# A sparse-attention stage: the products with the values queued behind the third group's transposes

**Profile.** One profiled execution on the slowest core, in us unless ns is written; L12 is line 12 of the kernel. 1 busy time (PEld: TensorE's weight loads), 2 busy tenths in 40 slices (PEclk: granted clock), 3 DMA queues, 4 the chain that ended last, 5 costly groups with the idle time before them and its releaser, 6 DMA issues. The chain is left out here.

```text
span 2731.8 us, 39113 instructions
## 1 busy us (share of the span) xinstructions
PE 2415.3 (88%) x13225; PEld 1822.1 (67%) x13225; DVE 1491.8 (55%) x2343; ACT 1150.8 (42%) x1717; POOL 274.1 (10%) x280
## 2 busy tenths in 40 slices
PE   8995499999997999978999788849999999999928
PEld 3441299999536888864456454548888889889813
DVE  3004755555434444223013774359899989989942
ACT  6103222322202444111100565048888888888810
POOL 0002623434000000000000000110000000000020
PEclk9996699999989999989999899869999999999969
DMA  3210000000202222231223000069999999999831
GB/s 143 70 53 0 0 1 0 0 0 0 116 0 71 98 97 95 94 137 54 76 80 123 32 1 1 31 257 358 342 354 365 345 354 368 344 354 367 309 146 62
DMA packets 97884, 389.20 MB, mean 142 GB/s; under 512 B 11488, under 2 KB 12000, under 8 KB 93664
## 3 DMA queue, kind: packets, MB, share of 16 engines
q1 hardware_dynamic: 91904, 367.95, 36.7%
q0 software_dynamic: 5920, 20.46, 2.0%
HBM read 374.20 MB, written 12.07 MB: 141 GB/s over the span
## 5 line engine op out<-in xcount | busy, mean ns | idle before, releaser
L2011 DVE TENSOR_TENSOR moe_lo<-moe_raw,moe_hi 128x1024 fp32r<-128x1024 f32 x506 | 605.5, 1222 | 85.8 <-ACT moe_hi L1965 84.0
L1965 ACT ACTIVATE moe_hi<-moe_raw 128x1024 fp32r<-128x1024 f32 x506 | 532.6, 1059 | 126.4 <-PE bank L1956 64.5
L1938 PE MATMUL bank<-moe_hi,moe_gh 128*128 128x256 f32 x1320 | 376.3, 285 | 23.9 <-DVE moe_h L2020 16.1
L1939 PE MATMUL bank<-moe_lo,moe_gh 128*128 128x256 f32 x1320 | 371.8, 282 | 0.0
L1940 PE MATMUL bank<-moe_hi,moe_gl 128*128 128x256 f32 x1320 | 371.5, 281 | 0.0
L1938 PEld LDWEIGHTS bank<-moe_hi,moe_gh 128*128 128x128 f32 x1320 | 249.6, 189 | 30.7 <-DVE moe_h L2020 21.9
L1939 PEld LDWEIGHTS bank<-moe_lo,moe_gh 128*128 128x128 f32 x1320 | 249.7, 189 | 0.6
L1940 PEld LDWEIGHTS bank<-moe_hi,moe_gl 128*128 128x128 f32 x1320 | 249.8, 189 | 0.0
L1000 DVE TENSOR_TENSOR ffn_lo<-ffn_raw,ffn_hi 128x1024 fp32r<-128x1024 f32 x66 | 80.9, 1226 | 205.5 <-ACT ffn_hi L971 205.5
L461 PE MATMUL bank<-slot_a 128*128 128x128 f32 (+1 forms) x1216 | 161.7, 278 | 0.0
L971 ACT ACTIVATE ffn_hi<-ffn_raw 128x1024 fp32r<-128x1024 f32 x66 | 70.0, 1061 | 192.6 <-PE bank L947 103.6
(11 more groups left out here) (331 smaller groups left out, 4175.7 us busy)
## 6 DMA issues: line engine op xcount, KB each, us to landing
moe_raw<-in_m_up SPq DMA_DIRECT2D x341, 512.0 KB, 5.9
moe_raw<-in_m_down SPq DMA_DIRECT2D x165, 512.0 KB, 6.3
ffn_raw<-in_w_up SPq DMA_DIRECT2D x44, 512.0 KB, 3.5
slot_a<-in_w_rkv SPq DMA_DIRECT2D x6, 2048.0 KB, 8.2
ffn_raw<-in_w_down SPq DMA_DIRECT2D x22, 512.0 KB, 3.5
rows_y<-moe_y POOLq DMA_DIRECT2D x15, 512.0 KB, 6.7
slot_b<-in_w_kv SPq DMA_DIRECT2D x6, 1024.0 KB, 4.9
slot_a<-in_w_o_a SPq DMA_DIRECT2D x2, 2048.0 KB, 10.8
```

Of the source, the lines that this page charges most:

```text
L1938: pe.matmul(out, gh[:, cols], wh[:, w], start=first, stop=False)
L1939: pe.matmul(out, gh[:, cols], wl[:, w], start=False, stop=False)
L1965: act.activation(hi[u % RING][:, :], raw[u % RING][:, :], ACT.Copy).then_inc(s["hi"], 1)
L2011: dve.tensor_tensor(lo[u % RING][:, :], raw[u % RING][:, :], f32(hi[u % RING][:, :]), ALU.subtract).then_inc(s["lo"], 1)
```

**Timings so far.**

| what | value |
|---|---|
| time, median of 3 runs (lowest to highest) | 2734.26 us (2729.88 to 2734.72) |
| the profiled execution, its time and its span | 2733.46 us, 2731.8 us |
| busy over the span: PE, DVE, ACT | 2415.3, 1491.8, 1150.8 us |
| attention: first scores at, last product with the values starts at | 1514.7 us, 1688.5 us |
| L1455 (transposes), 128x128, from `arena_b` and from `slot_b` | 160 of 292 ns and 160 of 290 ns |
| L1467 (values), 512, 384, 256, 128 columns | 64 each, of 618, 486, 379, 273 ns |

**Computes.**

```python
def attend_chunk(args):
    c, q_c, qr_c, g_c = args
    ...
    s = jnp.einsum('bgrqd,bgnd->bgrqn', q_c, k_cmp) * scale
    p_cmp = masked_softmax(s, cmp_end[None, :] <= t[:, None])
    o_cmp = jnp.einsum('bgrqn,bgnd->bgrqd', p_cmp.astype(v_cmp.dtype), v_cmp)
    ...
    s = jnp.einsum('bgrqd,bgqkd->bgrqk', qr_c, k_sel) * scale
    p = masked_softmax(s, (key_pos <= t[None, None, :, None])[:, :, None])
    o_slc = jnp.einsum('bgrqk,bgqkd->bgrqd', p.astype(v_sel.dtype), v_sel)
    ...
    s = jnp.einsum('bgrqd,bgkd->bgrqk', qr_c, kw) * scale
    p = masked_softmax(s, wmask)
    o_win = jnp.einsum('bgrqk,bgkd->bgrqd', p.astype(vw.dtype), vw)
    o = g_c[..., 0:1] * o_cmp + g_c[..., 1:2] * o_slc + g_c[..., 2:3] * o_win
    return o.astype(h.dtype)
```

**Patch.** In the loop over the units on TensorE, the calls of `values(u - 1)` and `compressed_values((u - 3) // 2)` are moved from behind `turn(u, 1)` to the end of the unit's period, behind `turn(u, 2)`. No other engine's queue is changed, and no semaphore's counts or waits.

```diff
                 if more:
                     scores(u + 1, 2)
                 turn(u, 1)
-                if u:
-                    values(u - 1)
-                if u >= 3 and u % 2 == 1:
-                    compressed_values((u - 3) // 2)
                 if u in turn_at:
                     turn_compressed(u, turn_at[u])
                 if u in first_at:
...
                     scores(u + 2, 0)
                 if u not in first_at:
                     turn(u, 2)
+                if u:
+                    values(u - 1)
+                if u >= 3 and u % 2 == 1:
+                    compressed_values((u - 3) // 2)
             values(U - 1)
             compressed_values(KT - 1)
```

**Estimate beforehand.** TensorE was taken to bound the stage, with only its waits changing. Ordinary units (+1 us), units 2, 7 and 14 (+0.9 each) and unit 5 (-0.6) summed to about +3 us: 2737 us, range 2730 to 2743.

**After the run.** Run time stayed within half a per cent, down by 0.15%.

Over 20 runs of each, the kernel after took 2731.15 us (median; 2725.78 to 2732.33) and the kernel before 2734.55 us (2729.88 to 2739.62). The ratio is 0.9985 with a 95% interval of 0.9979 to 0.9992: 3.4 us less, a small but real gain, where a small loss was forecast. The profiled execution of after took 2730.78 us, its span is 2729.1 us (before: 2731.8). Busy times hardly moved: PE 2412.8 us, DVE 1490.8, ACT 1153.2.

A forecast was written before the change was run, and what follows sets the result against it.

The forecast's parts named there:

- minus 0.6 us for unit 5: In unit 5 the compressed scores serve as cover, so its waits were to go: minus 0.6 us.
- The old waits: TensorE's two waits per period for ScalarE's copies, 0.36 us before the first group's transposes and 0.26 before the second's, together 0.62.
- TensorE's work stays the same, what can change is its idle time: On TensorE throughout the stage: its work was taken as unchanged at full granted clock, busy 10.32 of 11 us, only idle time changing.
- The new wait of 0.7 us ahead of the third group's transposes: Between second and third groups' transposes only the next scores remain: 2.7 us of cover against ScalarE's 3.43, about 0.7 us wait.
- Plus 0.1 us in each of nine ordinary units: In some nine ordinary units a new wait of about 0.7 us replaces the old 0.62, 1 us in all.
- Unit 2, plus 0.9 us forecast: In unit 2 the compressed transposes directly follow the second group's and wait about 1.5 us for its copy, against 0.62.
- Unit 7 was forecast alike: In unit 7 the compressed transposes wait about 1.5 us for the second group's copy, against 0.62: plus 0.9 us.
- Unit 14, plus 0.9 us forecast: Unit 14 has no next scores between the second and third groups' transposes: plus 0.9 us.
- The end, forecast as even: The last unit was to gain the cover of one copy and pay for one; no net size given.
- The way to the other side: VectorE, given scores 2.3 us earlier, stops holding TensorE: half a microsecond in 16 units, 2726 us; over 0.2% faster: 0.12.

**Why the prediction was wrong.**

Forecast was 2737 us, a loss of 0.1%; measured was a gain of 0.15% (2731.15 us against 2734.55). The main cause of the gain is in one unit of sixteen, unit 5, which holds the compressed scores of the second half, and there it is in the main TensorE's clock. Before, the clock fell to half among those 64 short products and stayed there for 6.8 us, which cost 3.1 us of TensorE's time; two waits of 1.2 us together fell away too. The unit took 16.68 us before and 12.43 after, 4.25 of the 5.1 us that the stage gained in the traces.

That the gain sits in this unit is shown by runs. With the values moved in unit 5 alone the whole kernel took 0.9983 of before (0.9973 to 0.9994), the gain of the whole change; with them moved in all units but unit 5 it took 1.0001 (0.9991 to 1.0011). With the compressed scores put ahead of the values in unit 5, and nothing moved behind the third group's transposes, unit 5 took 12.46 us at full clock and the kernel 0.9989 (0.9980 to 0.9998) of before. So it is the order around those short products that counts, or the moment at which it brings them, and not a move behind the third group's transposes. The share of the clock within the unit is read from the durations of the same products in one trace of each kernel.

The forecast of the waits failed by itself, too. Without its minus 0.6 us for unit 5 it stood at about plus 3.6 us, 1.0013 of before. The kernel that moved the values in all the other units, with the slow clock of unit 5 kept, took 1.0001 (0.9991 to 1.0011), and its stage was 0.9 us shorter in the trace. The old waits had been counted too low, as the points below show.

Point by point:

- "TensorE's work stays the same, what can change is its idle time": this is the step that failed. The work in instructions was the same, its time was not. The share of the clock had been read in an ordinary stretch, where it was full, and taken for the whole stage. A window over unit 5 of before shows a granted clock of 0.51 for 6.5 us, with the engine busy all the time, and the same products, transposes and scores there took 3.1 us less at full clock.
- "Unit 5 loses its waits, minus 0.6 us": minus 4.25, of which 3.1 are the clock and 1.2 two waits, 0.26 and 0.95 us.
- The new wait of 0.7 us ahead of the third group's transposes, in the place of the old ones: it came, with 0.73 us, for the reason given, the copy of the second group that ScalarE ends 0.14 us earlier.
- "Plus 0.1 us in each of nine ordinary units": minus 0.13 on average over units 8 to 13. The old waits had been read in one unit, 0.36 and 0.26 us. That is the kind with an odd number; the units between them had 0.36 and 0.74, since there ScalarE copied a finished output out first (0.58 us from 1616.34 on, in unit 8) and came 0.5 us later to the copy of the transposes that TensorE waited for. So the old price was 0.62 and 1.10 in turn, not 0.62, and the second kind gained 0.38 us where 0.1 was to be lost.
- Unit 2, plus 0.9 us forecast: plus 0.60. The trace has a wait of 0.99 us ahead of the compressed transposes, on the copy of the second group, as argued. Unit 7 was forecast alike and came out 0.43 us shorter: it has such a wait too, 1.32 us, but before, 3.4 us of the unit passed at half clock, and after, none did. In the kernel with all units but unit 5 moved, where unit 7 had its 3.4 us at half clock as before, it came out 0.64 us longer (12.85 against 12.21).
- Unit 14, plus 0.9 us forecast: minus 0.37. Its new wait is there, 1.59 us, but a wait of 1.20 us ahead of the next first group went with it, which the forecast had left out.
- The end, forecast as even: plus 1.16 us, with 3.4 us at half clock in the last unit, which cost 1.5. This is a part that the gain gave back. With unit 5 alone moved the last unit had 6.8 us at half clock and took 13.75 us against 10.76 before. Of the eight traces, all four with the full clock in unit 5 have the half clock in the last unit. Of the four with the half clock in unit 5, three have the full clock at the end, and one, with the compressed values alone moved behind, has the half clock in both places (10.2 and 6.8 us). So a fall avoided in the middle came with one at the end each time, but a fall in the middle doesn't rule it out; why isn't shown.
- The way to the other side, that VectorE would hold TensorE less: a part of it is there, 0.95 us at the end of unit 5 and 0.74 in unit 6, far from half a microsecond in each of 16 units, and it comes from unit 5 alone (unit 6 took 11.49 us with all but unit 5 moved, as before, and 10.74 with unit 5 alone).

What stays open is why the clock fell. The page "TensorE: Matmul & The Clock Gate" of the Trainium skill, section "What's actually happening", says that a gate sets the clock by how busy the engine has been recently, and lists half rate as the state after idle time. The two levels are what the traces here show, but the fall in unit 5 of the kernel before came after 5.3 us in which every window that was read shows TensorE busy without a gap, so here the measurement goes against that entry. What was going on were products with few columns (32), and the clock fell 2.0 to 2.8 us after the first of them where products with the values stood directly ahead, and not where transposes did. The runs don't show a rule. The moment at which the short products came changed with the order in each of them, and in unit 0 the clock fell at the end of the first compressed scores in every trace, although these follow directly on transposes there.

**What to carry to other kernels.**

Before pricing a change of order in TensorE's queue, read the granted clock over every kind of unit in the stage, not over an ordinary one: a half-clock stretch of 6.8 us in one unit of sixteen was worth 3.1 us here, more than what all the rearranged waits brought together (some 2 us). A stretch of many short products (here 64 with 32 columns) is where to look, and the cheap trial is to change what stands ahead of it. Then look at the whole stage again, as the slow clock can turn up elsewhere: with unit 5 alone changed, 3.0 us came back as a loss in the last unit. And read waits in two neighbouring periods, as an alternating pattern hides half of them; here every second period had one copy more on ScalarE.

**What the runs showed of the hardware.**

TensorE's clock fell to half while the engine was busy without a gap (1.00 in the windows from 1577.7 to 1583 of before), during products of 64 rows and 32 columns, and was back at full 6.8 us later; at half clock 8 transposes took 1.90 us instead of 1.03. Products of two heads that write different halves of the output ran side by side when they stood next to each other, starting 6 ns apart, and 16 of them (512 to 128 columns) took 2.3 us. With 8 short products of 64 rows and 32 columns put between the heads the same 16 took 5.45 us at the same full clock, and the short ones went from 0.46 to 0.57 us for eight, so the whole took 11.0 us instead of 7.0. A gain at one place of the stage (4.8 us in units 5 and 6 of the kernel that had the values moved in unit 5 alone) was followed by a loss of 3.0 us at its end, by the clock again. And one and the same kernel, the one before, took 2734.01 us at a mean granted clock of 0.937 and 2747.07 us at 0.932.
